# Own block's q, gq and gg projections as three rounded products, transposed attention values, summed own directions and moved adaLN units

## The edit

- q0, q1, gq, gg0 and gg1 take the same path as the other units: split by ScalarE and VectorE, then three rounded products for each k-tile. The exact branch and the separate copy of the own activations are gone; kv is the first unit.
- Attention's weighing swaps its operands: the values are the stationary operand, the probabilities move, and the result comes transposed. The softmax denominators are then turned in place of the weighed values, and multiplied in afterwards.
- Own GLA: VectorE adds the masked products of the two directions, and TensorE applies the values once for each group (2 steps in place of 4).
- The adaLN units 20 and 21 are loaded to other places and computed by the output projection instead of around the far blocks. Units 22 and 23 stay late.
- The second norm's turned activations are passed to the FFN in quarters rather than halves.
- The places of the first FFN weights, and the order of all step lists and of the loads, change.

```diff
-UNITS = ["q0", "q1", "kv", "gkz", "gq", "gv0", "gg0", "gv1", "gg1", "gkz far", "gv0 far", "gv1 far", "wo0", "wo1", "wo2", "wo3"]
+UNITS = ["kv", "q0", "q1", "gkz", "gq", "gv0", "gg0", "gv1", "gg1", "gkz far", "gv0 far", "gv1 far", "wo0", "wo1", "wo2", "wo3"]
...
-EXACT = ["q0", "q1", "gq", "gg0", "gg1"]
...
-    UNIT_HIGH = {u: HIGH[n % 2] for n, u in enumerate(u for u in UNITS if u not in EXACT)}
-    UNIT_PLACE.update({"kv": RAW[0], "q1": RAW[1], "wo2": LATE[1], "wo3": UNIT_PLACE["gv1 far"]})
+    UNIT_HIGH = {u: HIGH[n % 2] for n, u in enumerate(UNITS)}
+    UNIT_PLACE.update({"kv": RAW[0], "q0": RAW[2], "q1": RAW[1], "wo2": LATE[1], "wo3": UNIT_PLACE["gv1 far"]})
...
+    ADA_PLACE.update({ADA - 4: ("ffn", F_ADA), ADA - 3: ("tail", 0)})
...
             pe.wait_ge(*ring_free(RING[p - 2]))
-            if u in EXACT:
-                pe.wait_ge(h_first.sem, h_first.at(h_event(s)))
-                pe.wait_ge(h_second.sem, h_second.at(h_event(s)))
-                pe.wait_ge(*unit_in(u))
-                for k in range(KT):
-                    mm = pe.matmul(ps[:, p % 2, 0:n], h_own[:, k, :], place(UNIT_PLACE[u], n, arena)[:, k, :], start=(k == 0), stop=(k == KT - 1))
-                mm.then_inc(projected.sem, 1)
-                return
             pe.wait_ge(h_lo.sem, h_lo.at(h_event(s)))
...
-            kv = (h // 4) * HEAD
+            kv, at = (h // 4) * HEAD, (h % 2) * HEAD
             for b in range(KEYS // P):
-                mm = pe.matmul(weigh_ps, probT[:, b * P:(b + 1) * P], val[:, b, kv:kv + HEAD], start=(b == 0), stop=(b == KEYS // P - 1))
+                mm = pe.matmul(weigh_ps[at:at + HEAD, :], val[:, b, kv:kv + HEAD], probT[:, b * P:(b + 1) * P],
+                               start=(b == 0), stop=(b == KEYS // P - 1), tile_position=(0, at))
             mm.then_inc(weighed.sem, 1)
...
         def own_value(n):
-            pe.wait_ge(masked.sem, masked.at(n))
+            pe.wait_ge(masked.sem, masked.at(n + 2))
...
-            g = n % 2
             for h in range(4):
-                c = (g * 4 + h) * HEAD
+                c = (n * 4 + h) * HEAD
                 mm = pe.matmul(own_ps[:, c:c + HEAD], am[:, n, h, :], gv_own[:, c:c + HEAD], start=(n == 0 and h == 0), stop=False, skip_group_check=True)
-            if n == 3:
+            if n == 1:
                 mm.then_inc(own_values.sem, 1)
...
-            if j == 0:
-                pe.wait_ge(h2_lo.sem, h2_lo.at(half))
...
                 t = half * KT // 2 + k
+                if j == 0 and t % 2 == 0:
+                    pe.wait_ge(h2_lo.sem, h2_lo.at(t // 2))
...
         def weigh(h):
             act.wait_ge(weighed.sem, weighed.at(h))
-            act.activation(mix[:, h * HEAD:(h + 1) * HEAD], weigh_ps, ACT.Copy).then_inc(o_kept.sem, 1)
+            half = slice(h % 2 * HEAD, (h % 2 + 1) * HEAD)
+            act.activation(weighT[half, h // 2, :], weigh_ps[half, :], ACT.Copy).then_inc(o_kept.sem, 1)
...
-            dve.tensor_tensor(m, m, den[:, :].unsqueeze(2).broadcast_to([P, AH, HEAD]), ALU.mult).then_inc(attended.sem, 1)
+            dve.tensor_copy(m, den[:, :].unsqueeze(2).broadcast_to([P, AH, HEAD])).then_inc(attended.sem, 1)
+
+        def mix_scale():
+
+            dve.wait_ge(mix_turned.sem, mix_turned.at(0))
+            dve.tensor_tensor(weighT, weighT, mix_part(0), ALU.mult).then_inc(attended.sem, 1)
...
+            if n >= 2:
+                own.made(x)
+                own.wait()
+                x = dve.tensor_tensor(am[:, n - 2, :, :], am[:, n - 2, :, :], am[:, n, :, :], ALU.add)
             x.then_inc(masked.sem, 1)
```

More of the change, by code:

```diff
@@ L205 @@
[L205 to L224, removed]
@@ L225 @@
-    ("state", 7, 1), ("ada", 22), ("state", 8, 1), ("inter", 0), ("state", 9, 1), ("wo", 0), ("inter", 1), ("mix turn", 1), ("ada", 23), ("wo", 2),
-    ("mix turn", 2), ("wo", 1), ("wo", 3), ("ada row", 22), ("keep warm", "mixed"), ("h2 turn",), ("keep warm", "second norm"), ("f in", 0, 0),
[6 rows of a table removed]
+    ("split", "kv"), ("split", "q0"), ("keep warm", "start"), ("ada", 0), ("split", "q1"), ("ada turn", 0), ("split", "gkz"), ("split", "gq"),
+    ("gates stack",), ("split", "gv0"), ("stat", 1), ("stat", 0), ("ada", 4), ("ada turn", 4), ("split", "gg0"), ("stat", 2), ("ada", 1),
@@ new lines @@
+    ("kv part", 0, 2), ("kv part", 2, 2), ("kv part", 3, 2), ("kv part", 4, 2), ("proj", "kv", 1), ("proj", "kv", 0), ("proj", "kv", 2),
+    ("proj", "kv", 3), ("proj", "kv", 4), ("proj", "q0", 1), ("ada", 8), ("proj", "q1", 1), ("ada", 9), ("split", "wo2"), ("ada row", 8),
+    ("k turn", 1), ("ada row", 9), ("proj", "gkz", 1), ("proj", "gkz", 0), ("ada", 10), ("k turn", 0), ("proj", "gkz", 2), ("ada", 11), ("k turn", 2),
+    ("z", 1), ("ada row", 10), ("proj", "gkz", 3), ("z", 0), ("ada row", 11), ("ada", 12), ("logit", 1), ("proj", "gkz", 4), ("ada", 13),
@@ new lines @@
+    ("proj", "gkz far", 5), ("stat", 9), ("weigh", 7), ("proj", "gkz far", 6), ("state", 3, 1), ("own sums",), ("z", 5), ("mix turn", 0),
+    ("proj", "gkz far", 7), ("z", 6), ("logit", 5), ("proj", "gkz far", 8), ("suf", 5), ("own turn",), ("logit", 6), ("z", 7), ("proj", "gkz far", 9),
+    ("suf", 6), ("proj", "gv0 far", 5), ("h", 5), ("z", 8), ("logit", 7), ("proj", "gv0 far", 6), ("suf", 7), ("own inner", 0), ("logit", 8),
+    ("z", 9), ("proj", "gv0 far", 7), ("suf", 8), ("own inner", 1), ("logit", 9), ("proj", "gv0 far", 8), ("proj", "gv0 far", 9), ("suf", 9),
@@ new lines @@
+    ("proj", "gv1 far", 5), ("h", 6), ("state", 5, 0), ("proj", "gv1 far", 6), ("state", 6, 0), ("proj", "gv1 far", 7), ("state", 7, 0),
+    ("own inner", 2), ("proj", "gv1 far", 8), ("state", 8, 0), ("proj", "gv1 far", 9), ("state", 9, 0), ("own inner", 3), ("own values", 0),
+    ("state", 5, 1), ("own values", 1), ("state", 6, 1), ("state", 7, 1), ("ada", 20), ("state", 8, 1), ("inter", 0), ("state", 9, 1), ("wo", 0),
+    ("mix turn", 1), ("ada row", 20), ("ada", 21), ("inter", 1), ("ada", 22), ("wo", 2), ("mix turn", 2), ("wo", 1), ("wo", 3),
@@ L233 @@
+    ("keep warm", "mixed"), ("ada", 23), ("ada row", 21), ("keep warm", "second norm"), ("h2 turn",), ("f in", 0, 0), ("f in", 0, 1), ("f in", 1, 0),
[5 rows of a table added]
 ]
 ACT_STEPS = [
-    ("ada", 0), ("square", 1), ("square", 0), ("stat", 1), ("square", 2), ("split", "kv"), ("square", 3), ("square", 4), ("stat", 0),
-    ("gates stack",), ("ada", 4), ("stat", 2), ("stat", 3), ("h near", "own", 0), ("h near hi", "own", 0), ("h near", "sides", 0), ("stat", 4),
-    ("ada", 1), ("h near", "context", 0), ("ada", 5), ("h near hi", "sides", 0), ("h near hi", "context", 0), ("h near", "own", 1),
@@ L239 @@
[L239 to L250, removed]
@@ L255 @@
-    ("proj", "gkz far", 5), ("h hi", 8), ("h", 9), ("h hi", 9), ("state", 3, 1), ("attended",), ("proj", "gkz far", 6), ("own sums",),
-    ("proj", "gkz far", 7), ("mix turn", 0), ("logit", 5), ("split", "gv0 far"), ("suf", 5), ("logit", 6), ("proj", "gkz far", 8), ("own turn",),
-    ("suf", 6), ("proj", "gkz far", 9), ("proj", "gv0 far", 5), ("logit", 7), ("split", "gv1 far"), ("proj", "gv0 far", 6), ("suf", 7), ("logit", 8),
-    ("suf", 8), ("proj", "gv0 far", 7), ("logit", 9), ("proj", "gv0 far", 8), ("split", "wo0"), ("suf", 9), ("weights",), ("proj", "gv0 far", 9),
@@ new lines @@
+    ("h near", "own", 0), ("stat", 2), ("square", 4), ("h near hi", "own", 0), ("ada", 1), ("h near", "sides", 0), ("stat", 3),
+    ("h near hi", "sides", 0), ("ada", 5), ("stat", 4), ("ada", 2), ("h near", "context", 0), ("h near", "own", 1), ("ada", 6),
+    ("h near", "sides", 1), ("h near hi", "context", 0), ("ada load first", 0), ("h near", "context", 1), ("h near hi", "own", 1),
+    ("h near", "own", 2), ("ada", 3), ("h near", "sides", 2), ("h near hi", "sides", 1), ("ada", 7), ("h near hi", "context", 1),
@@ new lines @@
+    ("h near", "context", 2), ("h near hi", "own", 2), ("h near hi", "sides", 2), ("split", "q0"), ("h near hi", "context", 2), ("h near", "own", 3),
+    ("h near", "sides", 3), ("h near", "context", 3), ("h near hi", "own", 3), ("ada load first", 1), ("h near hi", "sides", 3),
+    ("h near hi", "context", 3), ("proj", "kv", 1), ("proj", "kv", 0), ("proj", "kv", 2), ("proj", "kv", 3), ("proj", "kv", 4), ("split", "q1"),
+    ("proj", "q0", 1), ("ada load", 8), ("proj", "q1", 1), ("split", "gkz"), ("proj", "gkz", 1), ("ada load", 9), ("k turn", 1), ("proj", "gkz", 0),
@@ new lines @@
+    ("split", "gq"), ("ada load", 10), ("k turn", 0), ("proj", "gkz", 2), ("q split",), ("k turn", 2), ("ada load", 11), ("proj", "gkz", 3),
+    ("ada", 12), ("ada load", 12), ("logit", 1), ("proj", "gkz", 4), ("ada", 13), ("split", "gv0"), ("logit", 0), ("k turn", 3), ("proj", "gq", 1),
+    ("k turn", 4), ("ada load", 13), ("q turn",), ("logit", 2), ("proj", "gv0", 1), ("split", "gg0"), ("score", 0), ("proj", "gv0", 0), ("ada", 14),
```

(101 more changed lines are left out.)

109 lines of the change are left out of this document (51 added, 58 removed), and 37 rows, old and new, of tables (ACT_STEPS, DVE_STEPS, PE_STEPS).

## What the kernel has to compute

```python
def modulate(h, shift, scale):
    return h * (1.0 + scale) + shift
...
        ada = jax.nn.silu(c) @ w_ada[l] + b_ada[l]
        sh1, sc1, gt1, sh2, sc2, gt2 = jnp.split(ada[:, None, :], 6, axis=-1)
...
        h = modulate(rmsnorm(x, g_pre_mix[l]), sh1, sc1)
        q, k, v, gq, gk, gv, gg, zf, zb = split_columns(h @ w_in[l])
...
    o = (jnp.einsum('bhgnqk,bnkhd->bnqhgd', p[..., :n_win], vw)
         + jnp.einsum('bhgnqc,bchd->bnqhgd', p[..., n_win:], v_ctx))
...
        o_f, _ = gla_chunked(gq_h, gk_h, gv_h, la_f, s_f)
        o_b, _ = gla_chunked(flip(gq_h), flip(gk_h), flip(gv_h), flip(la_b), s_b)
        gla_lat = gla_output(o_f + flip(o_b), gg, g_gla_norm[l])

        y = jnp.concatenate([attn_lat, gla_lat], axis=-1) @ w_out[l]
        x = x + gt1 * rmsnorm(y, g_post_mix[l])

        f = swiglu(modulate(rmsnorm(x, g_pre_ffn[l]), sh2, sc2), w_ffn_in[l], w_ffn_out[l])
        x = x + gt2 * rmsnorm(f, g_post_ffn[l])
```

## Baseline

| | |
|---|---|
| median of three runs | 394.99 us (392.98 to 397.75) |
| the profiled execution's own time | 394.16 us |
| its span, slowest core | 392.1 us (cores 384.1 to 392.1) |
| TensorE matmul busy | 367.7 us (94%) |
| TensorE weight load busy | 308.1 us (79%) |
| VectorE busy | 231.7 us (59%) |
| ScalarE busy | 204.7 us (52%) |
| GpSimd busy | 32.7 us (8%) |
| DMA | 86.13 MB, mean 220 GB/s |
| chain that ended last | PE 80%, DMA 9%, DVE 4%, ACT 4% |

### One profiled run, no edit

One profiled execution on the slowest core, in us unless ns is written; L12 is line 12 of the kernel. 1 busy time (PEld: TensorE's weight loads), 2 busy tenths in 40 slices (PEclk: granted clock), 3 DMA queues, 4 the chain that ended last, 5 costly groups with the idle time before them and its releaser, 6 DMA issues.

```text
span 392.1 us, 6424 instructions; the slowest of 8 cores (384.1 to 392.1 us)
## 1 busy us (share of the span) xinstructions
PE 367.7 (94%) x2514; PEld 308.1 (79%) x2514; DVE 231.7 (59%) x356; ACT 204.7 (52%) x352; POOL 32.7 (8%) x86
## 2 busy tenths in 40 slices
PE   8779999889999998999999999897899999999994
PEld 5655797768898987888998997565788888888873
DVE  0089451334141427799754665786796689757953
ACT  2455560333464142786875334456786468646841
POOL 2000023822000000000323000000000000000000
PEclk9986998989999999998999999998988888888888
DMA  6999996955750725787202053769999799799001
GB/s 211 310 351 349 329 277 205 279 227 194 251 201 13 292 87 162 206 330 221 105 3 107 2 216 107 245 241 302 303 338 344 256 320 363 263 315 375 38 0 54
DMA packets 13625, 86.13 MB, mean 220 GB/s; under 512 B 1907, under 2 KB 2171, under 8 KB 4124
## 3 DMA queue, kind: packets, MB, share of 16 engines
q1 hardware_dynamic: 11284, 68.95, 52.2%
q10 hardware_dynamic: 2312, 16.78, 12.7%
HBM read 85.20 MB, written 0.52 MB: 219 GB/s over the span
## 4 chain that ended last, share of the span: by engine, by line
PE 80%; DMA 9%; DVE 4%; ACT 4%; issue 1%; SPq 1%; DVEq 0%; ACTq 0%
PE ps L884 21%; PE ps L1113 18%; PE ps L1140 9%; PE ps L782 5%; DMA arena<-in_x_slots 5%; PE ps L874 5%; PE ps L858 4%; DMA ada_mem<-in_w_ada 3%; PE ps L1087 2%; PE ps L934 2%; PE ps L927 1%; PE ps L999 1%; DVE arena_r L1509 1%; PE ps L972 1%; PE ps L840 1%
## 5 line engine op out<-in xcount | busy, mean ns | idle before, releaser
L884 PE MATMUL ps<-arena_r 128*128 128x256 f32 (+1 forms) x720 | 98.4, 294 | 1.6 <-DVE arena_r L1509 1.6
L884 PEld LDWEIGHTS ps<-arena_r 128*128 128x128 f32 x720 | 93.3, 195 | 5.1 <-issue 3.4
L1792 DVE TENSOR_TENSOR arena_r<-arena,att_r 128x2048 fp32r<-128x2048 f32 x17 | 38.8, 2285 | 2.8 <-ACT att_r L1417 2.8
L1792 DVE TENSOR_TENSOR arena_r<-arena,ada_mem_r 128x2048 fp32r<-128x2048 f32 x16 | 36.3, 2287 | 5.0 <-ACT ada_mem_r L1417 5.0
L1509 DVE TENSOR_TENSOR arena_r<-arena,arena_r 128x1024 fp32r<-128x1024 f32 (+1 forms) x22 | 26.5, 1246 | 20.8 <-ACT arena_r L1258 20.7
L1113 PE MATMUL ps<-arena_r,gla_mem_r 128*128 128x512 f32 x88 | 37.7, 429 | 0.0
L1417 ACT ACTIVATE att_r<-arena 128x2048 fp32r<-128x2048 f32 x17 | 32.1, 1909 | 3.2 <-PE ps L1140 1.9
L1113 PE MATMUL ps<-att_r,gla_mem_r 128*128 128x512 f32 x88 | 30.7, 433 | 1.1 <-DVE gla_mem_r L1788 1.1
L1417 ACT ACTIVATE ada_mem_r<-arena 128x2048 fp32r<-128x2048 f32 x16 | 30.5, 1909 | 2.0 <-PE ps L1113 1.0
L1113 PE MATMUL ps<-ada_mem_r,gla_mem_r 128*128 128x512 f32 x88 | 31.1, 439 | 0.0
L1258 ACT ACTIVATE arena_r<-arena 128x1024 fp32r<-128x1024 f32 (+1 forms) x22 | 22.4, 1067 | 16.1 <-PE ps L884 5.3
(11 more groups left out here) (241 smaller groups left out, 591.2 us busy)
## 6 DMA issues: line engine op xcount, KB each, us to landing
arena<-in_w_ffn_in SPq DMA_DIRECT2D x22, 1024.0 KB, 10.5
ada_mem<-in_w_ada ACTq DMA_DIRECT2D x16, 1024.0 KB, 7.1
arena<-in_w_ffn_out SPq DMA_DIRECT2D x11, 1024.0 KB, 8.7
...
```

What stands on the lines that cost most here:

```text
L884: mm = pe.matmul(ps[:, p % 2, 0:n], x[:, b, k, :], w[:, k, :], start=(m == 0), stop=(m == 3 * KT - 1))
L1792: dve.tensor_tensor(f_low[F_PLACE[unit]], f_raw[F_PLACE[unit]], f_high[F_HIGH[unit]].bitcast(F32), ALU.subtract).then_inc(f_lo.sem, 1)
```

## Expected

TensorE was taken as the bound, busy for 367.7 of 392.1 us. Terms 2.4 + 2.0 + 1.5 + 2.5 - 2.0 = 6.4 us, perhaps one more from the first loads, took 395.0 to 388.0 us, 382 to 394 in 8 of 10 cases.

## Timing with the edit

New time over old: 1.005, so close to no change.

| | before | after |
|---|---|---|
| median | 395.0 us (20 runs) | 396.61 us (20 runs) |
| profiled execution, span of the slowest core | 392.1 us | 394.4 us |
| TensorE busy | 367.7 us | 367.4 us |
| VectorE, ScalarE busy | 231.7, 204.7 us | 244.6, 214.0 us |

The ratio of after to before is 1.005, 95% interval 1.003 to 1.007: half a per cent slower. Executions in a second, slower state (up to 418.7 us before and 422.3 us after) are left out of the ratio. The forecast was 388.0 us.

A forecast was written before the change was run, and what follows sets the result against it.

The forecast's parts named there:

- the order of the first loads: Start of the kernel: the new order of the first loads may give one more microsecond, on top of the 6.4 us.
- Exact products: Five own units on TensorE: 80 exact instructions of 18.8 us become 120 rounded ones of 16.4 us, 2.4 us less.
- The price of the splits: Five new splits on ScalarE and VectorE, two weight buffers: q1, gkz and gq late, 2 us lost between 65 and 100 us.
- Own values: Own values on TensorE: they halve from 32 instructions and 4.0 us, so 2.0 us less.
- The weighing: Attention's weighing: 80 instructions stay, the load sets their time and falls from 128 to 64 columns, 1.5 us less.
- The moved adaLN units: Around the end of the mixing: two units move there, about 2 of 2.8 us fall into TensorE's idle time.
- handing on the second norm in quarters: Around the end of the mixing: shortens a wait by half a microsecond, 2.5 us together with the moved adaLN units.

## Review

### Why the prediction was wrong

**The main cause is the new order of the first 30 us.** The forecast was 388.0 us; the kernel took 396.6 us, against 395.0 us before. In the changed kernel the kv projection ends at 62.6 us on the mean of the cores instead of 58.0. That is 4.6 us, more than the 2.1 us by which the whole run became longer. TensorE stands idle for 6.0 us, waiting for a row of an adaLN unit that ScalarE copies in 0.37 us. The copy stood in ScalarE's queue behind a modulation step that needed a norm of VectorE. VectorE's queue began with a step that could not run until 24.8 us, and 3.2 us of work for the gates followed ahead of the norm. The Trainium skill (PSUM — Partial Sum Buffer, Engine vs sequencer instructions) calls the queues of these engines strict FIFO; by that rule, the trace agrees: the 0.37 us copy began 5.5 us after its data was there. With the two first norms moved to the head of VectorE's queue, the gates and kv's low part put behind them, and the copy moved ahead in ScalarE's, and nothing else changed, the longest such wait was 0.6 us, kv ended at 59.4 us, and the FFN began at 273.5 us instead of 277.1. With the new start alone on the old kernel the wait of 6.0 us appeared there too, and the FFN began at 279.0 us instead of 274.5 to 275.8. On cores with a mean granted clock of 0.95 or more that kernel's span was 380.9 us, against 376.7 us of the old kernel on the same chip.

**Where the prediction went wrong.** It set the order of the first loads down as "may give one more" microsecond, without following the first steps of each queue in the diff. This step failed, by about 5.6 us: the order cost 4.6. Of these, 2.2 us were idle time and 2.4 us were the same 372 instructions taking longer, at a granted clock of 0.875 instead of 0.944 in this stage.

It is the largest miss, not the only one. Behind the start the stages became 2.5 us shorter in all, where the forecast had 6.4 us. With the two queues mended as above, the cores with a mean clock of 0.95 or more had spans of 377.2 and 378.0 us on two chips, against 376.7 us for the kernel before on both. So even then the change did not pay. The terms below say where the rest went.

**Exact products: right.** The forecast was 18.8 to 16.4 us, and 120 rounded instructions took 15.6. In the attention stage at the full clock an exact instruction costs 7.2/32 = 0.225 us and a rounded one 0.130 us. An exact product is two instructions, so it costs 0.45 us against 0.39 us for three rounded ones. The Trainium skill (FP8 and Floating Point Precision, TensorE Precision Notes) gives four passes through the array for true float32. With one pass for a rounded product, an estimate from that count is that three of them save a quarter; the trace shows 13%.

**The price of the splits: too high.** The forecast was 2 us lost while q, gk and gq wait for their weights. Idle time rose by 0.7 us ahead of gk and z and fell by 0.6 us behind it. With the exact products put back and the splits gone, the FFN began 3.0 us later. So the splits cost nearly nothing here: VectorE was busy for 62% and ScalarE for 54% of the span with them. The exception was seen when the old order of the start was put back: on one core ScalarE's split of q0 waited 4.7 us for its weights and held up kv behind it.

**Own values: size right, a wait left out.** The values of the own block's GLA fell from 4.0 us on TensorE to 2.2, near the 2.0 forecast. But TensorE now waits 0.7 us for VectorE's new addition of the two directions, so about 1.1 us are left.

**The weighing: wrong.** I had its weight load set the time and took off 1.5 us. Halving the loaded columns did cut a load from 191 to 136 ns, but an instruction that moves 128 columns in place of 64 costs as much: 10.3 us before and 10.4 after, for the same 80 instructions at the full clock. So nothing of the 1.5 us came. That the moved columns took over as the limit fits these numbers, but no run changed the two widths one by one.

**The moved adaLN units: half right.** I counted 2.5 us for them and for handing on the second norm in quarters. Idle time was filled: between the first output product and the FFN it fell from 4.0 to 1.3 us, and the stretch was 0.8 us shorter with two units more in it. No run takes the two parts of that apart. But the attention stage became 2.1 us longer although it computed one adaLN unit less (the stretch before the first score lost the other): its idle time rose from 0.6 to 2.4 us. Two waits of about 1 us each are new there, for ScalarE's root of a far block's norm, in steps that share one accumulator bank. They stayed when the five splits were taken out, so the splits are not their cause; that the tighter order of the bank's users causes them is read from the lists and was not tried.

**The rest.** Between the own sums and the output projection idle time rose from 1.6 to 2.7 us, 0.7 us of it the wait for the addition named above. The FFN took 0.8 us more, with idle time of 1.3 instead of 0.9 us. Summed, the stages give -0.7, -3.5, -1.3 and -0.8 us won against 4.6, 2.1, 0.9 and 0.8 us lost: 2.1 us longer.
